# An encoder block on one core: the q and gate copies move from VectorE to ScalarE, and the y transfers to SyncE's queue

## What was changed

VectorE runs the 67 scan steps without a break. ScalarE copies q (unscaled; the per-token scale is folded into the scores' scale) and six gate blocks (unscaled; VectorE scales them during attention). The making of the second output-matrix tile moves behind the scan. The y stores (a tile's eight wait for its gelu) and loads and the first two pairs' attention transfers are issued by SyncE, between weight loads; ScalarE keeps gelu. TensorE's order in the chunk outputs runs one half unit further ahead.

```diff
@@ SyncE @@
+            for t in range(KH):
+                load_in(U_G, 4 * HALF, 3 + (t + 4) // 8, ((t + 4) % 8,))
+                y_store(t)
+                if t:
+                    y_load(t - 1)
+                if t == 5:
...
+                    bias_load(sp, 0)
+                    att_load(sp, 0)
+                elif t == 6:
+                    bias_load(sp, 1)
+                    att_load(sp, 1)
+            load_in(U_G, 4 * HALF, 4, range(4, 6))
+            y_load(KH - 1)
+            load_in(U_G, 4 * HALF, 4, range(6, 8))
@@ ScalarE @@
             for n in range(4):
                 for k in range(4):
                     hi_unit(act, U_Q + DEPTH, 4 * n + k)
-                store_block(4 + n, q_d, SEQ)
-            split_loop(act, hi_unit, U_G, G_SCAN // 2, 8)
+                q_copy(n)
+            for n in range(G_SCAN):
+                for k in range(4):
+                    hi_unit(act, U_G + DEPTH, 4 * n + k)
...
+                gate_copy(n)
+            for t in range(KH):
+                hi_unit(act, U_G + 4 * G_SCAN + DEPTH, t)
                 act.wait_ge(s_ysb, t + 1)
                 act.activation(U2[:, PB * t:PB * (t + 1), :], U2[:, PB * t:PB * (t + 1), :],
                                ACT.Gelu_apprx_tanh).then_inc(s_yge, 1)
@@ VectorE @@
-            for n in range(4 + G_SCAN):
-                for c in range(min(SCAN_STEPS * n, NCH - 1), min(SCAN_STEPS * (n + 1), NCH - 1)):
-                    scan_step(c)
-                if n < 4:
-                    kq_block(4 + n, LIVE, 2, qm, 2 * ((n + 1) % 2))
-                else:
...
-                    gate_block(gate_na, 2 * (n - 4), 2 * ((n + 1) % 2))
+            for c in range(NCH - 1):
+                scan_step(c)
+            dve.nop().then_inc(s_scan, 1)
...
+                if b >= G_ATT - G_SCAN:
+                    n = b - (G_ATT - G_SCAN)
+                    dve.tensor_tensor(gate_na[:, 2 * n:2 * n + 2, :], gate_na[:, 2 * n:2 * n + 2, :],
+                                      rstd[:, LIVE:L].unsqueeze(1).to_broadcast([P, 2, NL]), ALU.mult).then_inc(s_gsc, 1)
...
-            pe.wait_ge(s_scan, 1)                    # TensorE
             for t in range(KH):
-                half_unit(U_G + 4 * G_SCAN, t, t % 4, 4, 0, hnh, hnl, LIVE, NL, 0)
+                if t + 1 < KH:
+                    gate_half(t + 1, 0)
+                if t == 0:
+                    pe.wait_ge(s_scan, 1)
+                chunk_out(t)
                 if t + 1 < KH:
                     kernels(t + 1)
-                chunk_out(t)
-                half_unit(U_G + 4 * G_SCAN, t, t % 4, 4, 1, hnh, hnl, LIVE, NL, 1)
+                    gate_half(t + 1, 1)
```

More of the change, by code:

```diff
@@ L43 @@
 PAIRS = GROUPS // 2
-SCAN_STEPS = 8
 GSLOTS = 3
@@ L122, in encoder_block @@
         tst = keep("token_stats", [P, 3, 4])
-        tsp = keep("key_scale", [P, 4])
+        tsp = keep("token_scale_by_partition", [P, 8])
+        qsc = tsp[:, 4:8]
         sgm = keep("half_signs", [P, 2])
@@ L161, in encoder_block @@
         drw2 = at("d_rows_spread", 83456 + 3200, [PAIRS, 2, CHUNK, GROUP])
+        prq = at("query_scale_row", 87552, [P, SEQ + 2])
         lst = at("step_rows", 83456 + 3712, [P, 8])
@@ L305, in encoder_block @@
         s_g = sem("gates_made")
+        s_ga = sem("gates_copied")
+        s_gsc = sem("gates_scaled")
+        s_qev = sem("q_block_copied")
         s_gs = sem("gate_sigmoid_made")
@@ L366, in by_query, with att_load, bias_load @@
             return tokens.rearrange("p (r t c) -> p t r c", r=GRID_ROWS, t=2)[:, :, ::-1, :]
+        def att_load(eng, b):
+            j = b % 2
+            eng.dma_start(qs[:, j, :], q_d[b, :, :]).then_inc(s_qkv[j], 16)
+            eng.dma_start(ks[:, j, :], k_d[b, :, :]).then_inc(s_qkv[j], 16)
+            eng.dma_start(va[:, j, :, :],
+                          v_d[:, 0:P, b * P:(b + 1) * P].rearrange("h p c -> p h c")).then_inc(s_qkv[j], 16)
+            eng.dma_start(vb[0:NB, j, :, :],
+                          v_d[:, P:WK, b * P:(b + 1) * P].rearrange("h p c -> p h c")).then_inc(s_qkv[j], 16)
+        def bias_load(eng, b):
+            if b > 1:
+                eng.wait_ge(s_bm, b - 1)
+            for ht in range(4):
+                head, t = 2 * b + ht // 2, ht % 2
+                rows = skew_d[QCOLS * t:QCOLS * (t + 1), DROWS * head:DROWS * head + GRID_ROWS, :]
+                by_row = bass.AP(rows.tensor, rows.offset, [[GRID_W, GRID_ROWS], [HEADS * DROWS * GRID_W, QCOLS],
+                                                            [1, GRID_ROWS * GRID_W]])
+                eng.dma_start(bi[:, b % 2, ht, :], by_row).then_inc(s_bl[b % 2], 16)
         @block.sync
@@ L417, in _, with y_store, y_load @@
                 load_in(U_Q, 0, i)
-            with sp.Fori(0, 4) as i:
-                load_in(U_G, 4 * HALF, i)
-            with sp.Fori(4, 8) as i:
+            def y_store(t):
+                sp.wait_ge(s_yge, t + 1)
+                for b in range(PB):
+                    for g in range(2):
+                        sp.dma_start(y_d[t, b, g, :, :, :].rearrange("c j n -> j c n"),
+                                     U2[64 * g:64 * g + 64, PB * t + b, :]).then_inc(s_yst[t % 2], 16)
+            def y_load(t):
+                sp.wait_ge(s_yst[t % 2], 128 * (t // 2 + 1))
+                sp.dma_start(yl[:, t, :, :].rearrange("p j n -> p (j n)"),
+                             y_d[t, :, :, :, :, :].rearrange("b g c j n -> (b g c) (j n)")).then_inc(s_yl, 16)
+            with sp.Fori(0, 3) as i:
+                load_in(U_G, 4 * HALF, i)
+            load_in(U_G, 4 * HALF, 3, range(4))
+            for t in range(KH):
[4 more added lines that the diff above has]
+                if t == 5:
+                    sp.wait_ge(s_pad3, 16 * GRID_W)
+                    for n in range(2):
+                        sp.wait_ge(s_kst[n], 16 * 8)
+                    sp.wait_ge(s_vst, 16 * 8)
+                    sp.wait_ge(s_gm, KH)
+                    bias_load(sp, 0)
[6 more added lines that the diff above has]
+            load_in(U_G, 4 * HALF, 4, range(6, 8))
+            with sp.Fori(5, 8) as i:
                 load_in(U_G, 4 * HALF, i)
@@ L508, in _ @@
                            rpb[0, :, ROW_WIN - GRID_ROWS:ROW_WIN - GRID_ROWS + DROWS, :]).then_inc(s_pad2, 16)
-            pool.wait_ge(s_lo, U_Q + DEPTH)
+            pool.wait_ge(s_lo, U_Q + DEPTH - 1)
+            lo_unit(pool, U_Q, DEPTH - 1)
             split_loop(pool, lo_unit, U_Q, ITERS_IN, 8)
@@ L527, in _ @@
                 lo_unit(pool, U_G + DEPTH + 4 * G_SCAN, n)
-                if n == 5:
+                if n == 6:
                     pool.wait_ge(s_gm, KH)
@@ L688, in _, with store_block @@
             v_copy(ITERS_IN - 1, 1, False)
-            def store_block(n, dst, width):
+            def store_block(n):
                 act.wait_ge(s_kev, n + 1)
                 for m in range(2):
-                    act.dma_start(dst[2 * (n % 4) + m, :, :], stg[:, n % 2, m, 0:width]).then_inc(s_kst[n % 2], 16)
+                    act.dma_start(k_d[2 * n + m, :, :], stg[:, n % 2, m, :]).then_inc(s_kst[n % 2], 16)
             def wt_copy(t):
@@ L721, in _ @@
                 if t % 2 == 1:
-                    store_block(t // 2, k_d, 2 * WK)
+                    store_block(t // 2)
                 for k in (2 * t + 2, 2 * t + 3):
@@ L725, in _, with q_copy, gate_copy @@
                         hi_unit(act, U_K + DEPTH, k)
+            def q_copy(n):
+                act.wait_ge(s_used, U_Q + 4 * (n + 1))
+                act.wait_ge(s_kst[n % 2], 32 * (n // 2 + 2))
+                banks = 2 * ((n + 1) % 2)
+                for m in range(2):
+                    act.activation(stg[:, n % 2, m, 0:SEQ].rearrange("p (t r c) -> p t r c", t=2, c=QCOLS),
+                                   by_query(ps[:, banks + m, 2:NL]), ACT.Copy)
+                act.activation(qm[:, 2 * n:2 * n + 2, :], ps[:, banks:banks + 2, 0:2], ACT.Copy).then_inc(s_qev, 1)
+                act.wait_ge(s_qev, n + 1)
+                for m in range(2):
+                    act.dma_start(q_d[2 * n + m, :, :], stg[:, n % 2, m, 0:SEQ]).then_inc(s_kst[n % 2], 16)
+            def gate_copy(n):
+                act.wait_ge(s_used, U_G + 4 * (n + 1))
+                banks = 2 * ((n + 1) % 2)
+                act.activation(gate_na[:, 2 * n:2 * n + 2, :], ps[:, banks:banks + 2, 0:NL], ACT.Copy).then_inc(s_ga, 1)
             for n in range(4):
@@ L728, in _ @@
                     hi_unit(act, U_Q + DEPTH, 4 * n + k)
-                store_block(4 + n, q_d, SEQ)
-            split_loop(act, hi_unit, U_G, G_SCAN // 2, 8)
-            def y_store(t):
+                q_copy(n)
+            for n in range(G_SCAN):
+                for k in range(4):
+                    hi_unit(act, U_G + DEPTH, 4 * n + k)
+                if n == 0:
+                    for m in range(2):
+                        act.wait_ge(s_kst[m], 16 * 8)
+                gate_copy(n)
+            for t in range(KH):
```

(130 more changed lines are left out.)

## The computation

```python
hn = rms_norm(h, norm1_g[l])
q, k, v, u, g_na, g_ssm = jnp.split(hn @ w_in[l], IN_SPLITS, axis=-1)
y_na = neighbourhood_attention(q, k, v, na_rpb[l]).reshape(b, L, NA_WIDTH) @ w_proj_na[l]
y_ssm = s5_branch(u, ...) @ w_proj_ssm[l]      # scan over 272 tokens, + D skip, gelu, GLU
mixed = jax.nn.sigmoid(g_na) * y_na + jax.nn.sigmoid(g_ssm) * y_ssm
h = h + mixed @ w_out[l]
h = h + conv_gated_ffn(rms_norm(h, norm2_g[l]), w_up[l], conv_w[l], conv_b[l], w_down[l])
```

## The kernel as it stood

| what | value |
|---|---|
| median of 3 runs | 1559.41 us (1556.64 to 1562.87) |
| the profiled execution | 1555.65 us, span 1553.9 us |
| PE busy | 1480.6 us (95%) |
| DVE, ACT, POOL busy | 555.9, 691.4, 1039.4 us |
| high half of a unit, ACT, mean | 1059 ns |
| low half of a unit, POOL, mean | 2412 ns |
| four skew transfers issued on SyncE's queue, in the K stage | 3.37 us |
| one weight load issued on SyncE's queue, in the K stage | 0.38 us |

### One profiled run, no edit

How to read it: one execution, slowest core, us unless ns; L and a number is a source line. 1 busy time by engine, 2 the same in 40 slices (tenths; PEclk the granted TensorE clock), 3 DMA queues, 4 the chain that set the end, 5 groups by cost and what they waited for, 6 DMA issues and landing times.

```text
span 1553.9 us, 33715 instructions
## 1 busy us (share of the span) xinstructions
PE 1480.6 (95%) x12881; PEld 1451.2 (93%) x12881; DVE 555.9 (36%) x1128; ACT 691.4 (44%) x914; POOL 1039.4 (67%) x490
## 2 busy tenths in 40 slices
PE   7899998889979999999999999999999999999996
PEld 5799898889879999999999999999999999999996
DVE  3474788887545414443222222222222210000002
ACT  4544442332154454444455455555545543333333
POOL 3400006774358767778778888888888887888883
PEclk9899999999989999999999999999999999999998
DMA  7797555554467645566555655665655555555552
GB/s 215 234 205 196 159 150 158 174 176 118 117 179 223 200 136 173 179 222 190 173 163 176 189 177 178 187 187 176 189 179 183 181 184 191 188 184 183 187 183 88
DMA packets 250964, 276.99 MB, mean 178 GB/s; under 512 B 30716, under 2 KB 237916, under 8 KB 249996
## 3 DMA queue, kind: packets, MB, share of 16 engines
q1 hardware_dynamic: 224576, 250.58, 53.2%
q10 hardware_dynamic: 26252, 25.35, 5.5%
q0 software_dynamic: 64, 0.07, 0.0%
HBM read 263.32 MB, written 12.39 MB: 177 GB/s over the span
## 4 chain that ended last, share of the span: by engine, by line
PE 72%; DVE 9%; issue 6%; POOL 4%; ACT 3%; ACTq 2%; DVEq 2%; DMA 1%; SPq 1%; POOLq 0%
PE ps L1433 17%; PE ps L1435 17%; PE ps L1434 17%; PE ps L1781 5%; PE ps L1782 5%; PE ps L1783 5%; POOL w_lo L454 4%; DVE ps L990 2%; DVE scan_states L1180 2%; DVEq L1179 1%; PE ps L1633 1%; ACTq L742 1%; ACT w_hi L450 1%; DVE w_lo L454 1%; DMA w_raw<-in_w_in 1%
## 5 line engine op out<-in xcount | busy, mean ns | idle before, releaser
L454 POOL TENSOR_TENSOR w_lo<-w_raw,w_hi 128x1024 fp32r<-128x1024 f32 x420 | 1008.2, 2412 | 468.1 <-ACT w_hi L450 305.1
L450 ACT ACTIVATE w_hi<-w_raw 128x1024 fp32r<-128x1024 f32 x464 | 488.9, 1059 | 748.9 <-PE ps L1435 504.2
L1433 PE MATMUL ps<-act_hi,w_hi 128*128 128x258 f32 (+2 forms) x2432 | 700.6, 288 | 30.6 <-POOL w_lo L454 23.1
L1435 PE MATMUL ps<-act_hi,w_lo 128*128 128x258 f32 (+2 forms) x2432 | 694.9, 286 | 0.0
L1434 PE MATMUL ps<-act_lo,w_hi 128*128 128x258 f32 (+2 forms) x2432 | 693.6, 285 | 0.0
L1433 PEld LDWEIGHTS ps<-act_hi,w_hi 128*128 128x128 f32 x2432 | 466.1, 192 | 37.2 <-issue 17.1
L1434 PEld LDWEIGHTS ps<-act_lo,w_hi 128*128 128x128 f32 x2432 | 466.6, 192 | 0.0
L1435 PEld LDWEIGHTS ps<-act_hi,w_lo 128*128 128x128 f32 x2432 | 464.7, 191 | 0.0
L1781 PE MATMUL ps<-hidden_hi,w_hi 128*128 (+1 forms) x704 | 198.6, 282 | 2.2 <-DVE gelu_ring L1386 2.2
L1782 PE MATMUL ps<-hidden_lo,w_hi 128*128 (+1 forms) x704 | 198.5, 282 | 0.0
L1783 PE MATMUL ps<-hidden_hi,w_lo 128*128 (+1 forms) x704 | 198.5, 282 | 0.0
(11 more groups left out here) (250 smaller groups left out, 1551.8 us busy)
## 6 DMA issues: line engine op xcount, KB each, us to landing
w_raw<-in_w_up SPq DMA_DIRECT2D x176, 512.0 KB, 3.5
w_raw<-in_w_in SPq DMA_DIRECT2D x128, 512.0 KB, 4.2
w_raw<-in_w_down SPq DMA_DIRECT2D x88, 512.0 KB, 3.6
w_raw<-in_w_out SPq DMA_DIRECT2D x32, 512.0 KB, 3.5
w_raw<-in_w_proj_na SPq DMA_DIRECT2D x16, 512.0 KB, 3.5
w_raw<-in_w_proj_ssm SPq DMA_DIRECT2D x16, 512.0 KB, 3.5
bias_rows<-skew_scratch ACTq DMA_DIRECT2D x32, 128.0 KB
w_raw<-in_w_glu SPq DMA_DIRECT2D x8, 512.0 KB, 3.4
```

The costliest lines, as they stand in the source:

```text
L450: act.activation(slot(whi, k), slot(raw, k), ACT.Copy).then_inc(s_hi, 1)
L454: pool.tensor_tensor(slot(wlo, k), slot(raw, k), slot(whi, k).bitcast(F), ALU.subtract).then_inc(s_lo, 1)
L1433: mm(o, slot(whi, k)[:, cols], xh[:, kt, lo:lo + n], start=kt == 0, stop=False)
L1435: ins = mm(o, slot(wlo, k)[:, cols], xh[:, kt, lo:lo + n], start=False, stop=kt == units * UKT - 1)
```

## Expected

The prediction took the scan, then a loop of stores, weight loads, splits and gelus in the chunk outputs, as bounds: about 20 us gained, all waited away and 2 to 3 more, giving 1562 us, range 1546 to 1574.

## Measured

The edit cost 0.8% of the run time.

| what | before | after |
|---|---|---|
| median | 1560.46 us (5 runs) | 1573.2 us (1569.22 to 1574.57, 5 runs) |
| ratio to before | | 1.008, 95% interval 1.0065 to 1.0096 |
| the profiled execution | 1555.65 us, span 1553.9 us | 1574.16 us, span 1572.4 us |

The changed kernel is slower by 12.7 us (0.8%). Where TensorE stands at four marks tells where the time went.

A forecast was written before the change was run, and what follows sets the result against it.

The forecast's parts named there:

- The scan: While VectorE scans, TensorE's forty weight units no longer wait for copies; chunk outputs begin about 20 us earlier.
- The loop: In the chunk outputs, stores, y load, weight landing, split and gelu follow in turn: some 10.8 us against TensorE's 7.1.
- The two long turns: Two turns in the chunk outputs also carry 5.7 us of bias and pair loads.
- The chunk outputs as a whole: TensorE ready for chunk outputs near 345 us; the weight split before the first attention values done about 450.
- The other side: Chunk outputs: loads land in 3.5 us, stores issue in 0.35, a turn is 8 us; time about 1542 us.
- the front's 20 us are waited away, and 2 to 3 more: The chunk outputs' start, about 20 us earlier, is lost again waiting in their loop, plus 2 to 3 us.

## Review

### Why the prediction was right or wrong

The main cause of the slowdown is a loop that the change closed between three engines. SyncE issued a tile's eight y stores ahead of the next weight load, and these wait for the tile's gelu; ScalarE split that weight unit ahead of the next gelu. So every gelu but the first waited for a weight load issued behind the gelu before. Swapping gelu and split alone, with all transfers left where the change put them, took the kernel from 1573.2 to 1546.67 us (kernel before: 1560.46 and 1558.08 in the two comparisons), and the eight gelus from 89.9 us to 59.6. With the transfers back on ScalarE's queue and the rest of the change kept, the time was 1539.15 us, 1.2% below the kernel before.

Point by point:

- The scan. Forecast: chunk outputs begin about 20 us earlier, since TensorE no longer waits for copies queued between scan steps. Measured: 18.3 us, counted from the last chunk input, in the changed kernel and in all three experiments. The step held, and so did the forecast that TensorE and the scan would be ready at nearly the same time: the last of the scan steps, 1.72 us each, ended at 350.05 us, and TensorE, with 170 matmuls per 20 us and without waiting, came to the first chunk output at 352.2.
- The loop. Forecast: a turn of some 10.8 us, two turns of 16.5 with bias and pair transfers, gelu 7 at 87 us behind gelu 0. Measured: 10.5, 18.8 and 89.9. The mechanism was right. The two long turns were undersized: the forecast charged only the issue of the extra transfers, 5.7 us, but the weight load queued behind them also landed later, after 7.79 us instead of 4.10.
- The chunk outputs as a whole, to the first attention values. Forecast, by its own marks (first chunk output near 345, first values 3.2 us after a split at 450): 108 us. Measured: 112.5, against 86.0 before.
- The other side. Forecast as the strongest way to be faster: loads land in 3.5 us and a store is issued in 0.35 us. Measured: 3.9 to 4.45 us for ordinary turns, and eight stores in 4.33 to 4.60 us, about 0.55 each. The way was closed.

The step that failed is the sum, "the front's 20 us are waited away, and 2 to 3 more", where the front is the earlier start of the chunk outputs. The forecast of 1562 us had the right sign, but the loss was 12.7 us, about five times what it gave. The measured 1573.2 us lie just inside the upper end of the range, 1574, and the outcome given the highest chance, 0.44 for a time within 0.5%, did not come; slower by over 0.5%, which came, had 0.29. In the marks of the two traces three terms make the difference: the front brought 1.5 us less than its 19.8 (364.8 less 345), the chunk outputs took 4 us more, and attention took 5.2 us that had no term at all. ScalarE copied six gate blocks unscaled, and VectorE had to scale them later, one in each of the last six attention pairs, right behind the pair's last weight unit. There VectorE is on the path: gate copy, probabilities, scores and the row maximum follow, and TensorE's values wait for that maximum. Five such waits summed to 4.6 us. With the scaling moved ahead of the wait for the last weight unit, they vanished, the stretch of attention returned from 109.0 to 103.5 us (103.8 before the change), and the kernel took 1566.28 us. The forecast followed ScalarE, SyncE and TensorE to the first values and had no term for work moved onto VectorE behind them.

### What to carry to other kernels

Before a transfer is moved to another engine's queue, write down what each entry of that queue waits for, and follow it round: a store that waits for a result, ahead of a load that this result's engine needs first, closes a loop whose turn is the sum of all its latencies. Here the order of two steps was enough to win back 23.2 of the 26.5 us that the loop's stretch had lost. Work that is deferred to a lightly loaded engine still has to be placed where that engine is idle, not between the last input and the answer that another engine waits for.

### What the runs showed of the hardware that was not expected

VectorE operations on two SBUF operands took several times as long when they began inside an operation of GpSimd. The scaling of one gate block (128x516) took 681 ns at its shortest, and a median of 2355 ns where it was moved into idle time. VectorE's and GpSimd's timelines of that kernel (start, us, engine, line):

```profile
526.92 2.36 DVE L1315 TENSOR_TENSOR gate_na<-gate_na,rstd 128x516 f32<-128x516 f32 x1
...
534.22 0.70 DVE L983 TENSOR_TENSOR gate_ssm<-ps,rstd 128x516 f32<-128x516 f32 x1 [4.94 <-PE ps L1460]
```

```profile
526.24 2.48 POOL L510 TENSOR_TENSOR w_lo<-w_raw,w_hi 128x1024 fp32r<-128x1024 f32 x1 [3.05 <-ACT w_hi L506]
```

The scaling begins inside GpSimd's low half and ends 0.56 us after it (529.28 against 528.72), about its own undisturbed time; the gate copy of the same size that reads PSUM took 0.70 us. The Trainium skill, SBUF — State Buffer, section Who interferes with whom, says that a VectorE instruction with two SBUF inputs contends with a GpSimd instruction that reads SBUF, and that the later one is blocked until the first ends. This pair of rows agrees. On the path, in the changed kernel, the six scalings took 0.69 to 2.21 us; the longest ran (506.72 to 508.93) while GpSimd made low halves (503.66 to 511.18). How much of TensorE's waits is GpSimd's was not isolated.

The same shows in the kernel with gelu ahead of the split, on VectorE and then on GpSimd:

```profile
371.91 2.93 DVE L1017 TENSOR_TENSOR g_nat<-pow_out,c_states 128x512 f32<-128x512 f32 x1
```

```profile
371.86 2.43 POOL L510 TENSOR_TENSOR w_lo<-w_raw,w_hi 128x1024 fp32r<-128x1024 f32 x1 [4.26 <-ACT w_hi L506]
```

The product begins 0.05 us into the low half and ends 0.55 us behind it (374.84 against 374.29); the same product took 0.68 us just before. It is a part of the matrix for which TensorE there waited 2.2 us, and after which its granted clock was 0.62.
